# Pairwise attention scores and results, post norms by token column, and a last store in pieces, in a two-block float32 network on one core

**Profiler page.** The page is one execution under the profiler, slowest core; times in us unless marked ns, Lnnn a source line. Parts: engine busy times, 40 slices in busy tenths (PEclk is TensorE's granted clock), DMA queues, the critical chain, the costliest instruction groups (busy, mean ns, idle before and its releaser), DMA issues.

```text
span 3652.0 us, 63248 instructions
## 1 busy us (share of the span) xinstructions
PE 3487.9 (96%) x21734; PEld 3040.3 (83%) x21734; DVE 2332.6 (64%) x3749; ACT 1844.4 (51%) x2784; POOL 506.5 (14%) x546
## 2 busy tenths in 40 slices
PE   9999999999999999999999999999569999999997
PEld 8886878888888888878788888888458788888886
DVE  5776565555555766775765565778975665565566
ACT  5466454545454554544544444554554554444443
POOL 0000410011114100124000001124012100000105
PEclk9998999999999999999999999998589999999999
DMA  6560446565556555544455555653036466565555
GB/s 212 173 188 32 161 146 191 184 194 185 191 184 190 172 187 168 164 135 150 149 185 194 184 189 190 196 188 107 25 99 189 139 191 193 184 190 190 184 187 187
DMA packets 176004, 615.99 MB, mean 169 GB/s; under 512 B 18998, under 2 KB 28280, under 8 KB 175624
## 3 DMA queue, kind: packets, MB, share of 16 engines
q1 hardware_dynamic: 173180, 609.35, 52.1%
q10 hardware_dynamic: 2700, 4.96, 0.5%
HBM read 611.35 MB, written 2.88 MB: 168 GB/s over the span
## 4 chain that ended last, share of the span: by engine, by line
PE 89%; DVE 8%; ACT 1%; issue 1%; DMA 1%; POOL 0%; ACTq 0%; DVEq 0%; SPq 0%; POOLq 0%
PE bank L1849 53%; PE bank L1852 27%; PE m L1872 2%; DVE prod L1632 1%; DVE w_lo L984 1%; DVE st L1635 1%; DVE st L1637 1%; PE m L1874 1%; PE m L1862 1%; PE m L2055 0%; DVE y L1009 0%; PE m L2338 0%; PE m L2076 0%; PE m L2240 0%; ACT w_hi L426 0%
## 5 line engine op out<-in xcount | busy, mean ns | idle before, releaser
L984 DVE TENSOR_TENSOR w_lo<-w_raw,w_hi 128x1024 fp32r<-128x1024 f32 x1086 | 1335.4, 1251 | 826.7 <-ACT w_hi L426 821.4
L1849 PE MATMUL bank<-act,w_hi 128*128 128x512 f32 x6016 | 1513.1, 393 | 8.6 <-DVE w_lo L984 7.8
L426 ACT ACTIVATE w_hi<-w_raw 128x1024 fp32r<-128x1024 f32 x1090 | 1130.2, 1055 | 397.0 <-PE bank L1852 349.0
L1849 PEld LDWEIGHTS bank<-act,w_hi 128*128 128x128 f32 x6016 | 1082.5, 189 | 209.1 <-DVE w_lo L984 9.0
L1852 PEld LDWEIGHTS bank<-act,w_lo 128*128 128x128 f32 x6016 | 821.0, 190 | 58.9
L1852 PE MATMUL bank<-act,w_lo 128*128 128x256 f32 x6016 | 838.9, 282 | 0.0
L1849 PE MATMUL bank<-ffn,w_hi 128*128 128x512 f32 x2432 | 613.6, 393 | 1.3 <-DVE w_lo L988 1.0
L435 ACT ACTIVATE low<-bank 128x256 f32<-128x256 f32 x542 | 207.8, 383 | 778.9 <-PE bank L1852 778.1
L1849 PEld LDWEIGHTS bank<-ffn,w_hi 128*128 128x128 f32 x2432 | 436.2, 189 | 79.7 <-DVE w_lo L988 1.4
L992 DVE TENSOR_TENSOR ev<-bank,low 128x256 f32<-128x256 f32 x468 | 198.4, 424 | 248.4 <-ACT low L435 242.9
L1852 PEld LDWEIGHTS bank<-ffn,w_lo 128*128 128x128 f32 x2432 | 333.9, 190 | 25.2
(11 more groups left out here) (403 smaller groups left out, 2529.0 us busy)
## 6 DMA issues: line engine op xcount, KB each, us to landing
w_raw<-stream SPq DMA_DIRECT2D x1148, 512.0 KB, 3.4
bias<-toeplitz SPq DMA_DIRECT2D x4, 512.0 KB, 9.6
out<-res SPq DMA_DIRECT2D x4, 512.0 KB, 2.9
res<-x_t SPq DMA_DIRECT2D x2, 512.0 KB, 7.5
res<-x_t ACTq DMA_DIRECT2D x2, 512.0 KB, 10.6
bias<-toeplitz SPq DMA_DIRECT2D x4, 256.0 KB, 11.0
b_raw<-s_b ACTq DMA_DIRECT2D x1, 1024.0 KB, 5.9
c_raw<-s_c ACTq DMA_DIRECT2D x1, 1024.0 KB, 5.9
```

The source lines that it names most:

```text
L426: a(w_hi[:, q, :], w_raw[:, q, :], ACT.Copy).then_inc(hi_ready, 1)
L984: e.tensor_tensor(w_lo[:, q, :], w_raw[:, q, :], w_hi[:, q, :].bitcast(F32), ALU.subtract).then_inc(lo_ready, 1)
L1849: mm(bank[w][:, 0:2 * n], w_hi[:, q, wt], x(h * hk + k, 0, 2 * n), start=(h == 0 and k == 0), stop=False)
```

**Timings so far.**

| | before |
|---|---|
| median of 3 runs | 3654.17 us |
| the profiled execution: time, span | 3653.85 us, 3652.0 us |
| TensorE matmul busy | 3487.9 us (96%) |
| VectorE busy | 2332.6 us (64%) |
| ScalarE busy | 1844.4 us (51%) |
| GpSimd busy | 506.5 us (14%) |
| chain that ended last | PE 89%, DVE 8%, ACT 1%, DMA 1% |
| mean granted TensorE clock | 0.968 |

**Task.**

```python
def rms_norm(x, g):
    xf = x.astype(jnp.float32)
    y = xf * lax.rsqrt(jnp.mean(xf * xf, axis=-1, keepdims=True) + NORM_EPS)
    return (y * g.astype(jnp.float32)).astype(x.dtype)

def nsa_mixer(q, k_c, v_c, k_s, v_s, k_w, v_w, gates, ...):   # 16 heads of 64, 4 key groups
    def compress(t, pe, w1, w2):                               # 15 blocks of 32 keys
        blk = t[:, cmp_idx] + pe[:, None, :]
        blk = blk.transpose(0, 1, 3, 2, 4).reshape(B, n_cmp, G, CMP_LEN * dk)
        return jax.nn.gelu(blk @ w1) @ w2
    kc, vc = compress(k_c, ...), compress(v_c, ...)
    s_c = jnp.einsum('bsgrd,bngd->bgrsn', q, kc) * scale + bias_c
    p_c = jax.nn.softmax(jnp.where(valid_c, s_c, NEG_INF), axis=-1) * any_c
    o_c = jnp.einsum('bgrsn,bngd->bsgrd', p_c, vc)
    ...                                                        # at 256 tokens the selected blocks
    ...                                                        # and the window are plain causal attention
    return g_cmp * o_c + g_sel * o_s + g_win * o_w

# first block, mixer
h = [rms_norm(rglru_mixer(u, gate_in, ...)), rms_norm(nsa_mixer(...))] @ w_out
x = x + rms_norm(h, post_gain)
# every later layer, likewise
h = h + rms_norm(layer(rms_norm(h, g_pre)), g_post)
```

**Modification.** The compression's key blocks are split first, ahead of the product of the recurrence with its gate, and the gates are turned inside the compression's product. The squares for the recurrence's norm are taken while the compression runs. The scores of heads 0 and 1 and the bias of head 0 go ahead of the compressed branch's softmax. Scores and results are issued for two heads at a time, alternating between the lower and upper 64 rows (scores) or 64 columns (results), with score banks and transposed probabilities doubled. The weights of out1 are split inside the loop, and the sums of the attention's norm move into out1's first pair. In the six norms after products TensorE sums to one column for each 128 tokens, root and reciprocal act on two columns, VectorE multiplies them into an identity and TensorE spreads the result into PSUM, from which the 16 scalings read. The last store is cut into pieces of 4, 4, 4, 2, 1 and 1 tiles. One semaphore in the S5 stage is replaced by the chain helper.

```diff
-        for k in range(0, DT, 4):
-            sp_eng.wait_ge(res_added, ADDS[adds[-1]] - DT + k + 4)
-            sp_eng.dma_start(out.rearrange("(k p) t -> p k t", p=P)[:, k:k + 4, :], res[:, k:k + 4, :]).then_inc(sem("stored"), 16)
-        sp_eng.wait_ge(sem("stored"), 64)
+        pieces = ((0, 4), (4, 8), (8, 12), (12, 14), (14, 15), (15, 16))
+        for k, end in pieces:
+            sp_eng.wait_ge(res_added, ADDS[adds[-1]] - DT + end)
+            sp_eng.dma_start(out.rearrange("(k p) t -> p k t", p=P)[:, k:end, :], res[:, k:end, :]).then_inc(sem("stored"), 16)
...
+        def root_of_tokens(post):
+            s.wait_ge(sum_spread, NORM[post] + 1)
+            a(rstd[:, 0:2], m[5][:, 0:2], ACT.Sqrt, bias=eps_col[:, :], scale=1.0 / D).then_inc(root_taken, 1)
...
+            def block_high(kv):
+                s.wait_ge(sem("lru_vec"), 12 + kv)
+                s.wait_ge(sem("blk_pe"), kv + 1)
+                a(blk_s[:, kv, :, 0:60], blk[:, kv, :, :], ACT.Copy).then_inc(sem("blk_hi"), 1)
+            block_high(0)
             s.wait_ge(sem("in1_z"), 37)
             a(z[0:48, 36, :], z[0:48, 36, :], ACT.Sigmoid).then_inc(sem("gate_sig"), 1)
-
-            s.wait_ge(sem("lru_vec"), 13)
-            for kv in range(2):
-                s.wait_ge(sem("blk_pe"), kv + 1)
-                a(blk_s[:, kv, :, 0:60], blk[:, kv, :, :], ACT.Copy).then_inc(sem("blk_hi"), 1)
-
-
             c0 = PH["cmp"][0]
             hi(c0, 3)
...
             s.wait_ge(sem("tok_mm"), 2)
             a(g_tok[:, :, :], m[4][:, 0:96].rearrange("p (b c) -> p b c", b=2), ACT.Copy).then_inc(sem("tok_cp"), 1)
...
-                hi(c0 + 1, q)
+            def lru_square(k0, k1):
+                for k in range(k0, k1):
+                    s.wait_ge(sem("blk_ready"), 3)
+                    a(lru_n[:, k, :], z[:, k, :], ACT.Square).then_inc(squared, 1)
+            hi(c0 + 1, 0)
+            lru_square(0, 3)
+            hi(c0 + 1, 1)
+            lru_square(3, 6)
+            hi(c0 + 1, 2)
+            lru_square(6, 8)
             hidden(0)
...
                 a(hid[:, kv, :, :], m[2 + kv][:, 0:2 * NG * NCMP].rearrange("p (f n) -> p f n", f=2), ACT.Copy).then_inc(sem("cmp_cp"), 1)
...
-            a(v_cmp[:, :], m[1][0:NCMP, 0:256], ACT.Copy).then_inc(sem("cmp_cp"), 1)
-
-            for k in range(8):
-                a(lru_n[:, k, :], z[:, k, :], ACT.Square).then_inc(squared, 1)
-            s.wait_ge(sem("cmp_vec"), 3)
-            a(p_cmp[:, :, :], p_cmp[:, :, :], ACT.Exp).then_inc(sem("cmp_exp"), 1)
+            a(v_cmp[:, :], m[4][0:NCMP, 64:320], ACT.Copy).then_inc(sem("cmp_cp"), 1)
             norm("lru", z, 8, lru_n, LT * P, None)
-            a(no_use[:, :], eps_col[:, :], ACT.Exp)
-            for q in range(3):
-                hi(c0 + 2, q)
...
+
+            def lru_high(k0, k1):
+                s.wait_ge(sem("s_bias"), 2 * NH)
+                for k in range(k0, k1):
+                    s.wait_ge(scaled, SCALED["lru"] + k + 1)
+                    a(act[:, k, 0:T], lru_n[:, k, :], ACT.Copy).then_inc(act_hi, 1)
+            for it in range(NH + 1):
                 if it < NH:
                     att_exp(it)
-                if 1 <= it <= NH:
-                    att_copy(it - 1)
+                if it == 0:
+                    s.wait_ge(sem("cmp_vec"), 3)
+                    a(p_cmp[:, :, :], p_cmp[:, :, :], ACT.Exp).then_inc(sem("cmp_exp"), 1)
                 if it == NH:
-                    root_table()
-                    hi(PH["out1"][0], 3)
+                    lru_high(0, 3)
                 if it >= 4 and it % 2 == 0:
                     att_result(it // 2 - 2)
-                if it >= NH:
-                    for k in range(3 * (it - NH), min(3 * (it - NH) + 3, 8)):
-                        s.wait_ge(scaled, SCALED["lru"] + k + 1)
-                        s.wait_ge(sem("s_bias"), 2 * NH)
-                        a(act[:, k, 0:T], lru_n[:, k, :], ACT.Copy).then_inc(act_hi, 1)
+                if it:
+                    att_copy(it - 1)
+                if it in (2, 4, 6, 8):
+                    hi(PH["out1"][0], it // 2 - 1)
+                if it >= 4 and it % 2 == 0:
+                    att_square(it // 2 - 2)
+            lru_high(3, 6)
+            root_table()
+            lru_high(6, 8)
+            att_result(7)
+            att_square(7)
             s.wait_ge(sum_spread, NORM["nsa"] + 1)
             a(rms[:, :], m[5][:, 0:T], ACT.Sqrt, bias=eps_col[:, :], scale=1.0 / (LT * P)).then_inc(root_taken, 1)
...
         def add_residual(post, gain, low_part=None, between=None):
             n, base = NORM[post], DT * POSTS.index(post)
             v.wait_ge(root_taken, n + 1)
-            e.reciprocal(rstd[:, :], rms[:, :]).then_inc(rstd_ready, 1)
-            v.wait_ge(rstd_ready, n + 1)
+            chain(e.reciprocal(rstd[:, 2:4], rstd[:, 0:2]))
+            e.tensor_tensor(rms[:, :].rearrange("p (b q) -> p b q", b=2), ident[:, :].unsqueeze(1).to_broadcast([P, 2, P]),
+                            rstd[:, 2:4].unsqueeze(2).to_broadcast([P, 2, P]), ALU.mult).then_inc(rstd_ready, 1)
+            v.wait_ge(sem("rstd_spread"), POSTS.index(post) + 1)
 
             def scale(k):
-                e.scalar_tensor_tensor(y[:, k, :], y[:, k, :], gain(k), rstd[:, :], ALU.mult, ALU.mult).then_inc(y_scaled, 1)
+                e.scalar_tensor_tensor(y[:, k, :], y[:, k, :], gain(k), bank[0][:, 0:T], ALU.mult, ALU.mult).then_inc(y_scaled, 1)
             scale(0)
...
                         e.tensor_tensor_scan(lru_i[:, k, :], lru_a[:, k, :], lru_x[:, k, :], 0.0, ALU.mult, ALU.add).then_inc(vec, 1)
-                if u == 36:
-                    v.wait_ge(sem("lru_act"), 4)
-                    v.wait_ge(vec, 12)
-                    e.tensor_tensor(z[:, 0:LT, :], lru_i[:, :, :], z[:, LT:2 * LT, :], ALU.mult).then_inc(vec, 1)
...
-            for kv in range(2):
+            def block_low(kv):
                 v.wait_ge(sem("blk_hi"), kv + 1)
                 e.tensor_tensor(blk_s[:, kv, :, 60:120], blk[:, kv, :, :], blk_s[:, kv, :, 0:60].bitcast(F32),
                                 ALU.subtract).then_inc(sem("blk_ready"), 1)
+            block_low(0)
+            v.wait_ge(sem("lru_act"), 4)
+            v.wait_ge(sem("lru_vec"), 12)
+            e.tensor_tensor(z[:, 0:LT, :], lru_i[:, :, :], z[:, LT:2 * LT, :], ALU.mult).then_inc(sem("lru_vec"), 1)
             c0 = PH["cmp"][0]
             lo(c0, 3)
-            for q in range(4):
+            lo(c0 + 1, 0)
+            block_low(1)
+            for q in range(1, 4):
...
+            def compressed():
+                v.wait_ge(sem("cmp_scores"), 1)
+                pc = p_cmp[:, :, :]
+                chain(e.scalar_tensor_tensor(pc, m[4][:, 0:480].rearrange("p (j n) -> p j n", n=NCMP), HD ** -0.5,
...
-                        v.wait_ge(sem("s_mm"), 2 * it + at_ + 1)
-                        e.scalar_tensor_tensor(s_att[:, b, at_, :], m[at_][:, 0:384], HD ** -0.5, bias[:, it, :], ALU.mult, ALU.add).then_inc(sem("s_bias"), 1)
+                        v.wait_ge(sem("s_mm"), 4 * (it // 2) + 2 * at_ + b + 1)
+                        e.scalar_tensor_tensor(s_att[:, b, at_, :], score_bank[b][at_][:, 0:384], HD ** -0.5, bias[:, it, :], ALU.mult, ALU.add).then_inc(sem("s_bias"), 1)
...
@@ -1246,10 +1273,9 @@
                     v.wait_ge(sem("att_top"), 2 * it + 2)
                     e.tensor_scalar(stat[:, 64 + 8 * b:68 + 8 * b], stat[:, 80 + 8 * b:84 + 8 * b], -1.0, None, ALU.mult).then_inc(sem("att_max"), 1)
                 if it == 0:
+                    compressed()
+                if it == 3:
                     lo(c0 + 2, 0)
-                    lo(c0 + 2, 1)
-                if it == 2:
-                    lo(c0 + 2, 2)
...
-            lo(PH["out1"][0], 3)
+            for q in range(1, 4):
+                lo(PH["out1"][0], q)
...
         def norm(name, squares=None, kt=DT):
             if squares is None:
                 pe.wait_ge(y_squares, YSQ[name] + 2 * (DT - 1) + 1)
-                mm(m[5][:, 0:T], ones[:, :], ssum[:, :], start=True, stop=False)
+                for tb in range(2):
+                    mm(m[5][:, tb:tb + 1], ssum[:, 128 * tb:128 * tb + 128], ones[:, 0:1], start=(tb == 0), stop=False)
                 pe.wait_ge(last_square, POSTS.index(name) + 1)
-                mm(m[5][:, 0:T], ones[:, :], sq[:, DT - 1, :], start=False, stop=True).then_inc(sum_spread, 1)
+                for tb in range(2):
+                    last = mm(m[5][:, tb:tb + 1], sq[:, DT - 1, 128 * tb:128 * tb + 128], ones[:, 0:1], start=False, stop=(tb == 1))
+                last.then_inc(sum_spread, 1)
                 return
             for k in range(kt):
                 pe.wait_ge(squared, SQUARED[name] + k + 1)
                 last = mm(m[5][:, 0:T], ones[:, :], squares[:, k, :], start=(k == 0), stop=(k == kt - 1))
             last.then_inc(sum_spread, 1)
+
+        def spread(name):
+            pe.wait_ge(rstd_ready, NORM[name] + 1)
```

(178 more changed lines are left out.)

20 lines of the change are left out of this document (14 added, 6 removed).

**Predicted.** The prediction took VectorE's loop of about 4.3 us a head to be left once TensorE drops off the path. Its terms, 8 + 3 + 1 + 4 + 1 = 17 us saved, gave 3637 us, range 3628 to 3649.

**After the run.** The edit hardly moved the run time (-0.37%).

The changed kernel takes 3639.97 us, the median of 6 runs (3639.44 to 3643.97), against 3653.62 us of 6 runs of the kernel before. The ratio is 0.9963, with a 95% interval of 0.9951 to 0.9975: 13.65 us, or 0.37%, faster. The forecast was 3637 us, in a range of 3628 to 3649.

What follows compares the result with a forecast made beforehand.

Steps and rivals of the forecast that it cites:

- The loop: Attention heads: paired matmuls overlap, TensorE leaves the path, 4.55 us a head instead of 5.15; 14 steps save 8 us.
- The start: Attention's start: softmax moves behind first head, compression no longer waits 2.83 us for second split block; 3 us saved.
- The tail: Attention's end: norm sums inside out1 save about 1 us, with the chain root, reciprocal, eight scalings unchanged.
- The norms: Six norms after products: two-column reciprocal, less added identity product and spreading matmul, saves about 0.7 us each, 4 us in all.
- The store: Last store: begins after the last add either way, but carries one tile and not four; 1 us saved.
- The path to a slower kernel: Attention loop: TensorE clock stays at 0.50, 6 us a head, 12 us lost against 9 gained, 3657 us; slower 0.05.

**Why the prediction was right in its main part and wrong about the tail.**

In what follows, in1 and out1 are the first mixer's input and output products, a step is the time from one head's bias add on VectorE to the next head's, and the tail is the stretch from the last head's bias add to out1's second pair of tiles.

The main cause of the 13.65 us is that the matmuls of two heads now run side by side on TensorE. With the two heads of each pair issued one after the other, and all else of the change kept, the kernel took 3653.3 us where its own kernel before took 3655.6 us: 2.3 us of gain are left of 13.65 us (ratio 0.9991, interval 0.9981 to 1.0001, against 0.9963, 0.9951 to 0.9975). Part of that difference is a cost that the new order brings and the overlap hides: without it the last results end 5.6 us later behind the last head than before the change.

**The loop: 8 us forecast, 7.97 us measured.** The forecast took the overlap from eight matmul passes in 64x64 quarters that took 1.08 us together, and said that TensorE would leave the path and VectorE's loop of 4.3 us a head, with its wait for the transposes, would remain. The results of a pair went from two times 2.0 us to 2.1 us, the scores from 3.0 to 1.58 us, and the settled step is 4.17 us, for 4.32 and 4.71 us in turn before, with up to 0.97 us of that wait left. The Trainium skill, TensorEngine Tiling (Array Packing), Key Properties, says that different tiles can load weights and multiply in parallel; the trace agrees, with 1.9 times for the results and for the scores. The mean step, 4.58 us, was forecast as 4.55 us, and 6.8 of the 7.97 us were gained in the first five steps (31.69 to 24.91 us), where the granted clock before the change was 0.50, as the forecast had it too. That the size agrees to 0.03 us is partly luck. The 14 steps take 5.8 us more than 14 times 4.17 us. Of this, 4.0 us are in four steps in which the clock was at 0.50 for all or part (5.81, 4.77, 5.05 and 5.04 us), and the forecast placed low clock at the start only. The other 1.8 us are in a step of 5.97 us in which VectorE never waits: it also holds a split of weights (1.22 us) and the reciprocal of the recurrence's norm (1.75 us), and the clock was at 0.50 there as well. With only the scores issued one head after the other the gain shrank by 7.0 us (3649.1 us) although steps at full clock stayed at 4.17 us. So the overlap of the scores was worth nothing in steps at full clock; the loss came with the lower clock, in longer steps and in more of them.

**The start: 3 us forecast, 4.9 us measured, and for another reason.** The forecast said that the compression would no longer wait for its second split block and that the moved softmax would help. The compression did start 2.2 us sooner behind in1 (3.41 us, not 5.61; TensorE still waits 2.26 us for the first split block), but it ended 0.7 us later (20.2 us behind in1, not 19.5): with the squares between ScalarE's splits, TensorE waited 1.63 us for its last weights. What helped was that out1's weight splits left the gap between the first and the second head. With them put back, the second head came 3.1 us later in the trace, and the kernel took 3644.8 us against 3655.6 us of its own kernel before, a gain 2.8 us smaller. What gave the other 1.8 us was not isolated.

**The tail: 1 us of gain forecast, 3.4 us of loss measured.** This is the step that failed: "the sums of the attention norm inside out1 give about 1 us". From the last head's bias add to out1's second pair it took 26.64 us before and 30.01 us after. The forecast took the chain root, reciprocal, eight scalings as unchanged, and it is: 11.2 us from the root to the second pair in both kernels, with the split of the second pair's weights behind it. What it missed is that this chain, and not TensorE, sets the end, so whatever delays the root is paid in full. Moving the sums let out1 begin 1.6 us sooner behind the last head, but its first pair then took 16.5 us and not 11.6. Two things delay the root. The sums now stand behind the first tile of out1 and, with the second tile, take until 5.27 us behind the last results and not 1.66 us; with the sums put back ahead of out1 this was 1.69 us, the tail 27.19 us, and the kernel took 3638.3 us. And TensorE, done sooner, waits 2.86 us for the head before the last, its granted clock falls to 0.50, and the last two pairs of results take 4 us each; with that gap filled by matmuls whose product nothing reads, the results ended 3.2 us sooner, the tail took 26.61 us, and the kernel took 3638.2 us. Both kernels are only 1.7 and 1.8 us below the changed one's 3640.0 us, with gains (17.3 and 17.4 us) whose intervals overlap its own, so the two causes rest on the traces. The forecast knew the low clock as a danger for the loop, not for what follows it.

**The norms: 4 us forecast, 3.0 us in the traces.** The term was mis-sized. Four waits of six fell by 0.40 to 0.68 us, two by 0.10 and 0.15 us: there the spreading matmul or what leads to it ran at the lower clock (1.22 us in the last norm, 0.70 us in the first). The six series of 16 scalings, which now read PSUM, are 0.45 us shorter together. The forecast's own terms, 1.75 less 0.45 and 0.7 us, give 0.6 us a norm and not 0.7, and the reciprocal of two columns takes 0.17 us of that. With the norms put back the gain was 12.6 us and not 13.65 us, a difference inside the intervals (3643.1 us, 3.2 us above the changed kernel), so no time confirms the 3.0 us.

**The store: 1 us forecast, 0.94 us in the traces.** From the last add to the end it is 2.35 us with one tile in the last piece, 3.29 us with four.

The sum of the forecast, 17 us against 13.65 us, is off by the tail (4.4 us) and the norms (1.0 us), partly made up by the start (1.9 us). The path to a slower kernel, a clock of 0.50 through the whole loop and 6 us a head, did not come; it came in stretches.

**What to carry to other kernels.**

When two independent products use only half the rows or half the columns, issue them in turn and give each its own bank or half of one: here float32 passes in pairs took the time of single ones, and without it 2.3 of 13.65 us were left. The order of issue decides it: with the same matmuls one head behind the other, only the passes at the border ran together. Then look at what TensorE does once it is no longer the limit, for a gap of 2.86 us was followed by 10 us at half the clock; filling the gap gave back 3.2 us of the stretch behind it. Before moving work "into the shadow" of a product, find what that product's end waits for: sums that feed a norm on which the product's own second half depends are not in a shadow.

**What the runs showed of the hardware.**

The clock did not follow the busy share of TensorE. Before the change TensorE was busy all of 300 to 310 us at a granted clock of 0.50:

```profile
300.00:305.00 5.00, 5.00 (x16) 3.49 (x14) 3.33 (x6) 1.87 (x8) 0.00 (x0) 0.50 0.00 0
...
310.00:315.00 5.00, 5.00 (x25) 3.43 (x24) 2.30 (x6) 3.09 (x12) 0.00 (x0) 0.85 0.00 0
```

After it, TensorE was busy 3.36 of 5.00 us from 310 to 315 us at 1.00, and with the scores alone apart it was busier than with alternating heads from 310 to 330 us (17.44 us, not 15.64) at a lower clock (0.74, not 0.91). Part of such busy time is the low clock itself: those 17.44 us hold 105 matmuls, the 15.64 us hold 129. The Trainium skill, TensorE: Matmul & The Clock Gate, What's actually happening, says that activity releases the throttle. The kernel with the gap of 2.86 us filled agrees with it (the last two pairs of results at full speed); from 300 to 310 us the clock stayed at 0.50 although the row shows TensorE busy without a break.

A reciprocal of 128x256 elements took 1.75 us and one of 128x2 took 0.17 us on VectorE, while a multiplication of 128x256 took 0.43 us. It was the longest single operation in the chain of each norm.
